# Layer 0's attention in a two-layer decoder kernel: two heads of each key group per unit, probabilities scaled before they are turned, values stationary, the out-projection between the last units

## The diff under test

Units of layer 0 now hold two heads of each key group (four heads still), A first, then S and W in turn for each query tile and pair of heads. Every score matmul alternates between the two halves of the partitions. The maximum is taken of the negated scores (a minimum), so that exp needs no negation, and each exp waits for its own row alone; this part also holds for layer 1. `coefs0` makes one over the sum, with the gate, on DVE ahead of the turning; POOL multiplies the four rows of probabilities by it in place. PE turns the scaled rows one turn of the loop later than before. Values are now the weights (64 columns, one half of the output partitions for each group) and 256 columns of probabilities (two heads) move; the S and W units and the compressed branch add up in one PSUM bank. So the output comes out turned: ACT's cast and DVE's subtraction make its high and low parts at once, and `mix`, its transposes and the additions fall away. The low part of w_out moves from DVE to POOL. The out-projection of query tile 0 runs in turns 13 and 14 of PE's loop, ahead of the last units' products. DVE's first two FFN low parts move behind the first norm. The FFN's second chunks wait for the last product with values and for the out-projection.

```diff
-        units0 = [(kind, qt, g) for kind in "ASW" for qt in range(2) for g in range(2)]
+        units0 = [("A", qt, jj) for qt in range(2) for jj in range(2)]
+        units0 += [(kind, qt, jj) for qt in range(2) for jj in range(2) for kind in "SW"]
+        N0, TURN, SUM = len(units0), 3, 4
...
-                    sp.wait_ge(tr[1]["pe"], 4)
+                    sp.wait_ge(at[0]["o"], N0)
...
+                if q == 1:
+                    sp.wait_ge(outp[0], 4)
...
+            for i, (_, qt, jj) in enumerate(units0):
+                pool.wait_ge(a["coef"], i + 1)
+                for s in range(4):
+                    p_rows = s_sb[:, i % 4, s, 0:P * (qt + 1)]
+                    nc.gpsimd.tensor_scalar(p_rows, p_rows, coef[:, i % 2, s:s + 1], 1.0, ALU.mult, ALU.mult)\
+                        .then_inc(a["scaled"], 1)
+                if i >= 4:
+                    k = i - 4
+                    pool.wait_ge(wo_hi_made, k + 1)
+                    nc.gpsimd.tensor_tensor(w_out_lo[:, k, :], w_out[:, k, :], w_out_hi[:, k, :].bitcast(F32),
+                                            ALU.subtract).then_inc(wo_lo_made, 1)
...
+            def exp_rows(a, i, wk):
+
+                for h in range(4):
+                    act.wait_ge(a["biased"], 4 * i + h + 1)
+                    nc.scalar.activation(s_sb[:, i % 4, h, 0:wk], s_sb[:, i % 4, h, 0:wk], ACT.Exp,
+                                         bias=mx[:, i % 2, h:h + 1], scale=-1.0,
+                                         accum_out=sums[:, i % 4, h:h + 1]).then_inc(a["exp"], 1)
...
+            def mix_hi0(i):
+
+                chunks, tok = group_place(i)
+                act.wait_ge(at[0]["o"], i + 1)
+                copy(xTh[:, chunks, tok], ps[6][:, 0:S].rearrange("p (j q) -> p j q", j=2)).then_inc(mix_hi_made, 1)
...
-            act.wait_ge(at[0]["scores"], len(units0))
-            act.wait_ge(cmp_pe, 4)
             ln_params(0, "l0_ln1_g", "l0_ln1_b")
-            mix_hi(0)
...
+                v.tensor_tensor_reduce(out=s_sb[:, i % 4, n, 0:wk], in0=src, in1=bias, scale=-SCALE, scalar=init,
+                                       op0=ALU.add, op1=ALU.min, accum_out=mx[:, i % 2, n:n + 1])\
+                    .then_inc(a["biased"], 1)
...
-                dve.wait_ge(a["biased"], 4 * (i + 1))
-                v.tensor_scalar(neg[:, i % 2, :], mx[:, i % 2, :], -1.0, None, ALU.mult).then_inc(a["negmax"], 1)
...
+            def coefs0(i):
+                a = at[0]
+                kind, qt, jj = units0[i]
+                dve.wait_ge(a["exp"], 4 * (i + 1))
+                if i >= 2:
+
+                    dve.wait_ge(a["scaled"], 4 * (i - 1))
+                cf = coef[:, i % 2, :]
+                if kind == "A":
...
-            lo_up(0, ffn_up_hi[0], 0, ffn_up_part(0, 0))
-            lo_up(0, ffn_up_hi[1], 1, ffn_up_part(0, 1))
-            mix_lo(2)
-            mix_lo(3)
             for tt in range(TT):
-                out_add(outp[0], lambda n: n + 1, tt)
+                out_add(outp[0], lambda n: n + 1, tt, OUT0_BANK)
                 layer_norm(0, x, tt)
+                if tt == 0:
+                    lo_up(0, ffn_up_hi[0], 0, ffn_up_part(0, 0))
+                    lo_up(0, ffn_up_hi[1], 1, ffn_up_part(0, 1))
...
+                keys = {"A": kaT, "S": ksT, "W": kwT}[kind]
+                for n in range(2):
+                    for g in range(2):
+                        r = slice(DH * g, DH * g + DH)
+                        q = (qaT if kind == "A" else qbT)[r, 2 * jj + n, qt * P:(qt + 1) * P]
+                        last = mm(ps[2 * (i % 2) + g][:, n * S:n * S + wk], q, keys[r, 0:wk], start=True, stop=True)
+                last.then_inc(a["scores"], 1)
...
+                pe.wait_ge(a["scaled"], 4 * (i + 1))
...
+                vals = {"A": va, "S": vs, "W": vw}[kind]
+                for kt in range(qt + 1):
+                    for g in range(2):
+                        r = slice(DH * g, DH * g + DH)
+                        last = mm(ps[6][r, 0:S], vals[:, kt, r], pT0[:, i % 2, g, kt * S:(kt + 1) * S],
+                                  start=(kt == 0 and kind != "W"), stop=(kt == qt and kind == "A"))
+                if kind == "W":
+                    pe.wait_ge(cmp_v, CMP_DONE["turned"])
+                    for g in range(2):
+                        r = slice(DH * g, DH * g + DH)
+                        last = mm(ps[6][r, 0:S], vc2[:, r], cP[:, qt, S * jj:S * (jj + 1)], start=False, stop=True)
+                last.then_inc(a["o"], 1)
...
+            def out_proj0(tt, half):
+
+                tok, cols = slice(tt * P, (tt + 1) * P), slice(half * HALF, (half + 1) * HALF)
+                pe.wait_ge(mix_lo_made, 8 if tt else 6)
+                pe.wait_ge(wo_lo_made, KD)
+                if tt == 0 and half:
+                    pe.wait_ge(at[0]["biased"], 4 * N0)
+                for k in range(KD):
+                    last = three(ps[OUT0_BANK[2 * tt + half]][:, :], xTh[:, k, tok], mixT_lo[:, k, tok],
+                                 w_out_hi[:, k, cols], w_out_lo[:, k, cols], k == 0, k == KD - 1)
+                last.then_inc(outp[0], 1)
...
+            for i in range(N0 + SUM):
+                if i < N0:
+                    scores0(i)
+                if TURN <= i < N0 + TURN:
+                    turn0(i - TURN)
+                if i >= SUM:
+                    values0(i - SUM)
                 if i in CMP_AT:
                     compressed(CMP_AT[i])
-                if i == n0 + 1:
-
-                    pe.wait_ge(at[0]["biased"], 4 * n0)
-                    pe.wait_ge(w_added, 2)
-                    pe.wait_ge(cmp_v, CMP_DONE["mixed0"])
-                    transposes(1, mix, 0)
-            out_proj(0, 0)
```

More of the change, by code:

```diff
@@ L313, in build @@
         at = [{n: sem(f"at{layer}_{n}") for n in (
-            "scores", "biased", "negmax", "sink_arg", "exp", "sink_exp", "pt", "pt_v", "pt_a", "o", "o_out")} for layer in range(2)]
+            "scores", "biased", "sink_arg", "exp", "sink_exp", "coef", "scaled", "pt", "pt_v", "pt_a", "o", "o_out")} for layer in range(2)]
         lnx = [{n: sem(f"ln{i}_{n}") for n in ("var", "sd", "x")} for i in range(4)]
@@ L683, in pt_copy @@
                 copy(pT[:, i % 2, 2:4, 0:nk, :], src).then_inc(a["pt_a"], 1)
[L685 to L690, removed]
+            for i in range(N0 + SUM):
+                if i < N0:
+                    exps0(i)
+                if TURN <= i < N0 + TURN:
+                    pt_copy0(i - TURN)
+                if i >= SUM and closes_group(i - SUM):
+                    mix_hi0(i - SUM)
+                if i == 2:
                     act.wait_ge(cmp_v, CMP_DONE["z"])
@@ new lines, in bias_scores @@
+            def bias_scores(a, units, i):
+                u = units[i]
+                wk = P * (u[1] + 1)
+                dve.wait_ge(a["scores"], i + 1)
+                if i >= 2:
+                    dve.wait_ge(a["exp"], 4 * (i - 1))
+                if i >= 4:
+                    dve.wait_ge(a["pt"], i - 3)
+                dve.wait_ge(ts_made, i + 1)
+                for s, h in enumerate(heads_of(u)):
+                    bias = ts8[:, i % 2, (h - 4 * u[2]) * wk:(h - 4 * u[2] + 1) * wk]
+                    src = ps[2 * (i % 2) + s // 2][:, (s % 2) * S:(s % 2) * S + wk]
+                    score_row(a, i, s, src, bias, 3e38, wk)
@@ L1203, in _ @@
+            CMP_AT = {1: 1, 3: 2, 4: 3, 5: 4, 7: 5, 8: 6}
+            for i in range(N0 + SUM):
+                if i < N0:
+                    bias_scores0(i)
+                if 1 <= i <= N0:
+                    coefs0(i - 1)
+                if TURN <= i < N0 + TURN:
+                    pt_copy0(i - TURN)
+                if i >= SUM and closes_group(i - SUM):
+                    mix_lo0(i - SUM)
                 if i in CMP_AT:
                     cmp_step(CMP_AT[i])
-                if 6 <= i < 6 + KD:
-                    dve.wait_ge(wo_hi_made, i - 5)
-                    low(w_out_lo[:, i - 6, :], w_out[:, i - 6, :], w_out_hi[:, i - 6, :]).then_inc(wo_lo_made, 1)
@@ L1627, in _, with scores0 @@
             pe.wait_ge(front_a, a_jobs(NF))
-            def scores(a, units, i):
-                kind, qt, g = units[i]
+            def scores0(i):
+                a = at[0]
+                kind, qt, jj = units0[i]
                 wk = P * (qt + 1)
@@ new lines, in values0 @@
+            def values0(i):
+                a = at[0]
+                kind, qt, jj = units0[i]
+                pe.wait_ge(a["pt_v"], i + 1)
+                pe.wait_ge(a["pt_a"], i + 1)
+                if group_of(i) and kind != "W":
+                    pe.wait_ge(mix_lo_made, group_of(i))
+                vals = {"A": va, "S": vs, "W": vw}[kind]
+                for kt in range(qt + 1):
+                    for g in range(2):
[8 more added lines that the diff above has]
+                last.then_inc(a["o"], 1)
@@ new lines, in scores @@
+            def scores(a, units, i):
```

(9 more changed lines are left out.)

275 lines of the change are left out of this document (123 added, 152 removed).

## What the kernel has to compute

```python
qa, ka, va, qb, kvb, gb = _split_cols(x @ w_in, W_IN0_SIZES)
out_a = banded_gqa(qa, ka, va, table_a, A_WINDOW, sinks)          # A: 8 heads, 2 key groups, sinks
out_b = g[:, :, 0] * o_cmp + g[:, :, 1] * o_slc + g[:, :, 2] * o_win   # B: 8 heads, 2 key groups, 3 gated branches
mix = jnp.concatenate([out_a, out_b], axis=-1)
x = layer_norm(ALPHA * x + mix @ w_out, ln1_g, ln1_b)
return layer_norm(ALPHA * x + swiglu(x, ffn_gate, ffn_up, ffn_down), ln2_g, ln2_b)
```

## The kernel as it stood

| | |
|---|---|
| median of 3 runs | 1320.68 us (1319.27 to 1322.82) |
| the profiled execution | 1320.82 us |
| its span | 1319.0 us |
| PE busy | 1191.4 us, 90% |
| DVE busy | 971.2 us, 74% |
| ACT busy | 745.0 us, 56% |
| POOL busy | 18.9 us, 1% |
| layer 0's attention, first score to last product with values | 70.3 to 157.9 us of the span |
| layer 0's out-projection | 158.8 to 186.3 us |
| layer 1's attention units | 439.3 to 473.8 us |

### One profiled run, no edit

How to read it: one execution, slowest core, us unless ns; L and a number is a source line. 1 busy time by engine, 2 the same in 40 slices (tenths; PEclk the granted TensorE clock), 3 DMA queues, 4 the chain that set the end, 5 groups by cost and what they waited for, 6 DMA issues and landing times.

```text
span 1319.0 us, 15972 instructions
## 1 busy us (share of the span) xinstructions
PE 1191.4 (90%) x5684; PEld 967.2 (73%) x5684; DVE 971.2 (74%) x1170; ACT 745.0 (56%) x849; POOL 18.9 (1%) x16
## 2 busy tenths in 40 slices
PE   6989999999979896799999999999899899898883
PEld 5978777888858664688788788778677677676762
DVE  4455754555445534788888898898899999999995
ACT  3343424343311422666766767667778687788781
POOL 0100000000001300000000000000000000000000
PEclk9975699999979896899999999999999999999997
DMA  9450035555370322568978978978989989899880
GB/s 360 142 224 1 33 128 207 233 233 233 154 287 1 128 89 73 193 272 331 398 308 331 403 302 331 401 302 335 401 336 391 423 339 388 349 421 386 340 343 34
DMA packets 43950, 348.95 MB, mean 265 GB/s; under 512 B 5265, under 2 KB 11761, under 8 KB 18417
## 3 DMA queue, kind: packets, MB, share of 16 engines
q1 hardware_dynamic: 38592, 334.93, 62.6%
q10 hardware_dynamic: 5296, 13.24, 2.8%
HBM read 347.08 MB, written 1.07 MB: 264 GB/s over the span
## 4 chain that ended last, share of the span: by engine, by line
PE 65%; DVE 19%; issue 8%; ACT 6%; DMA 2%; DVEq 0%; ACTq 0%; SPq 0%
PE ps L1571 14%; PE ps L1573 14%; PE ps L1572 14%; DVE gu_lo L990 9%; PE ps L1552 6%; DVE dn_lo L990 3%; PE ps L1671 2%; PE ps L1645 2%; PE ps L1773 2%; ACT moe_up_hi L627 2%; PE ps L1774 1%; DVE W L1460 1%; ACT moe_dn_hi L627 1%; PE ps L1657 1%; DMA dn<-in_l_exp_down 1%
## 5 line engine op out<-in xcount | busy, mean ns | idle before, releaser
L990 DVE TENSOR_TENSOR gu_lo<-gu,moe_up_hi 128x2048 fp32r<-128x2048 f32 x176 | 402.5, 2288 | 36.8 <-ACT moe_up_hi L627 36.4
L627 ACT CAST moe_up_hi<-gu 128x2048 fp32r<-128x2048 f32 x176 | 336.7, 1914 | 0.0
L990 DVE TENSOR_TENSOR dn_lo<-dn,moe_dn_hi 128x2048 fp32r<-128x2048 f32 x88 | 201.4, 2288 | 11.8 <-ACT moe_dn_hi L627 11.7
L1773 PE MATMUL ps<-moe_up_hi,xg_hi 128*128 128x512 f32 x352 | 146.8, 417 | 39.8 <-DVE gu_lo L990 36.0
L627 ACT CAST moe_dn_hi<-dn 128x2048 fp32r<-128x2048 f32 x88 | 168.9, 1920 | 9.5 <-PE ps L1573 7.9
L1571 PE MATMUL ps<-moe_up_hi,xg_hi 128*128 128x512 f32 x352 | 140.7, 400 | 10.0 <-DVE gu_lo L990 7.5
L1774 PE MATMUL ps<-gu_lo,xg_hi 128*128 128x512 f32 x352 | 140.6, 400 | 0.0
L1572 PE MATMUL ps<-gu_lo,xg_hi 128*128 128x512 f32 x352 | 138.3, 393 | 0.0
L1573 PE MATMUL ps<-moe_up_hi,xg_lo 128*128 128x512 f32 x352 | 138.3, 393 | 0.0
L627 ACT CAST hT_hi<-ps 128x256 fp32r<-128x256 f32 x66 | 24.6, 373 | 187.8 <-PE ps L1927 98.6
L1773 PEld LDWEIGHTS ps<-moe_up_hi,xg_hi 128*128 128x128 f32 x352 | 67.5, 192 | 74.5 <-DVE gu_lo L990 57.0
(11 more groups left out here) (269 smaller groups left out, 2077.6 us busy)
## 6 DMA issues: line engine op xcount, KB each, us to landing
gu<-in_l_exp_gate_up SPq DMA_DIRECT2D x88, 2048.0 KB, 12.1
dn<-in_l_exp_down SPq DMA_DIRECT2D x88, 1024.0 KB, 11.8
gu<-in_l_ffn_gate_up SPq DMA_DIRECT2D x11, 2048.0 KB, 9.3
dn<-in_l_ffn_down SPq DMA_DIRECT2D x11, 1024.0 KB, 4.7
W<-in_l_w_out ACTq DMA_DIRECT2D x2, 4096.0 KB, 17.3
W<-in_l_w_in SPq DMA_DIRECT2D x4, 1608.0 KB, 13.4
W<-in_l_w_cols SPq DMA_DIRECT2D x5, 1024.0 KB, 12.6
gu<-in_l_cmpk_w SPq DMA_DIRECT2D x1, 2048.0 KB, 18.1
```

Source lines behind the costliest of these rows:

```text
L627: return nc.scalar.copy(dst, src)
L990: return v.tensor_tensor(dst, src, hi.bitcast(F32), ALU.subtract)
L1773: mm(dst, x_both(k), high[h][:, k % 4 * HALF:(k % 4 + 1) * HALF], start=(k == 0), stop=False)
```

## Timing with the edit

The edit saved 1.6% of the run time.

Four runs of the changed kernel have a median of **1298.86 us** (1298.6 to 1302.3), four of the kernel before beside them 1320.43 us (1319.3 to 1322.8). The ratio is **0.984, 95% interval 0.983 to 0.986**: 21.6 us less, where 28.7 were forecast (1292, range 1283 to 1303). The profiled execution after has a span of 1297.2 us, 21.8 less than before.

The account below looks back on a forecast made before the run. Layer 0's attention was taken as bound by TensorE at half clock. From 1320.8 us, -22.7 - 3.3 gave 1294.8 (clock low until the out-projection) and -28.4 - 3.3 gave 1289.1 (back early); forecast the middle, 1292 us, range 1283 to 1303.

Parts of the forecast that it names:

- step (6): Layer 0's first norm: parameters land 7 us after issue, at 154.4; fourth out-projection block ends at 163.6, 22.7 us less.
- (1) Start: Layer 0's first units go no faster; w_out lands at 91.1, PE turns unit 3 at about 94.3 us.
- (2) Pairs: Layer 0's turns 7 to 13: paired scores and values 2.0 us per 256-key unit at half clock; together 32.4 us.
- no pairs: Rival: layer 0's value products do not overlap; gain only 10 to 12 us, 1309 us; chance 0.06.
- (3) POOL: POOL's scalings (0.42, 0.55 us) and w_out low parts end at 124.8, hidden by PE's 130.6 by 6 us.
- POOL is the bound: Rival: scalings near 1 us end POOL's work at 139, 9 us after PE: 1301 us; chance 0.12.
- (4) Clock: If layer 0's clock returns early, PE's turns shrink by half and POOL sets the out-projection's start, about 126.5.
- early variant: Clock back early in layer 0: out-projection from 126.5, first block 5.6 us, end at 157.9, 28.4 us less.
- (5) Out-projection: Layer 0's out-projection from 130.6: first block 7.2 us if the clock is low, second block ends 145.3, low part 147.9.
- late variant: Clock low until layer 0's out-projection: start at 130.6, end at 163.6, 22.7 us less.
- (7) Nothing: Work taken off DVE is worth nothing while PE leads; FFN low parts behind the norm end just before the fourth block.
- Layer 1: Layer 1's attention loop: each exp waits for its own row, 0.6 us less per unit, 3.3 us less (0 to 5).

Follow-up runs that it names:

- e4: Changed kernel with the key-group loop outermost in layer 0's scores and values, one half after the other: 1300.84 us, 0.986.
- e10: Changed kernel with POOL's scalings run twice, first by 1.0 and then by the coefficient: 1318.16 us, 0.997.
- e1: Changed kernel with the norm's parameters asked for in turn 12 of ACT's loop instead of behind the loop: 1288.13 us, 0.974.
- a0: Changed kernel as it is, run again in a later batch: 1299.87 us, 0.983.
- e7: Changed kernel with norm parameters asked for in turn 12, w_out's load alone on the DMA engines, and w_out's low parts on DVE: 1282.47 us, 0.971.
- e9: e7 with query tile 0's two out-projection blocks behind PE's loop instead of between its last turns: 1283.05 us, 0.970.
- e6: Kernel before with only the minima of negated scores and per-row exps, in both layers: 1312.9 us, 0.995; run a second time, 1308.99 us.
- e3: Changed kernel with norm parameters asked for in turn 12 and SP holding the FFN's first chunk until w_out has landed: 1286.48 us, 0.973.
- e5: Changed kernel with w_out's low parts back on DVE, POOL doing the scalings alone: 1297.92 us, 0.984.

## Review

### Why the prediction came out as it did

The mechanism and the sign were right and the time lay in the range. The size was not: 21.6 us instead of 28.7. Six of the 7 us missed are in step (6), and what the other steps missed nearly cancels.

**(1) Start.** Right. w_out landed at 90.4 (91.1 forecast), and PE turned unit 3 at 93.62 (94.3).

**(2) Pairs.** Right in each price: 1.97 us for eight value instructions at half clock (2.0), 1.08 at full (1.1), 1.07 and 0.60 for W's four (1.0). The rival *no pairs* is gone by these rows. The rule of the Trainium skill that was weighed for it (TensorE: Matmul & The Clock Gate, Part 3, The mechanism: a weight load overlaps running matmuls only where its group of input rows differs) does not hold in them: the value products use all 128 input rows, and the measured 1.97 us decides. The reason that I gave for scores, neighbours on different halves, is not the right one (e4).

**(3) POOL.** The prices lay near the range's lower end: 0.35 and 0.46 us against 0.42 and 0.55, for the 28 rows 11.6 us where the range was 11.3 to 17.2, and the low part 2.35. Yet "PE's 130.6 hides it, by 6 us" failed: the last low part ended at 127.78, 3 us later than forecast in spite of the cheaper scalings, since POOL waited for coefficients (3.10, 2.63 us), and PE was there first. PE waited 3.99 us. The rival *POOL is the bound* was right in what it named, though not in its price: not a scaling near 1 us, but the eight low parts of 2.35 us, 18.8 of POOL's 36 us from 91.5 to 127.8. e10 shows that nearly each further microsecond of POOL is paid.

**(4) Clock.** The early variant came true up to the out-projection: full from about 112 us. The start it gave, 126.5, was 127.9. What it left out is that PE would lose the clock again by waiting for POOL: behind the 3.99 us of rest the matmuls take 0.63 us each until 132.75 (0.39 at full clock), and the first block took 7.9 us rather than 5.6.

**(5) Out-projection.** 18.0 us from its start to the third block's (127.92 to 145.90), against 17.3 from 130.6 in the late variant. That variant had the low clock at this block, so its length was right, and the third block began between the two variants, 147.9 and about 142 (157.9 less the 15.7 us from there to the end).

**(6) Norm.** This step was too short. From the start of the third block to the last addition it had 15.7 us; the trace has 21.65. I let the parameters land 7 us after their issue; they took 9.6 and 10.2 beside the 2 MB chunk, so DVE stood 6.78 us rather than 3. Then came what was not in the sum: PE rested for the same 6.78 us and lost its clock. The turning of x took 1.97 us instead of 1.0, and the fourth block 7.1 us instead of 5.5 (160.4 to 167.5, where DVE's addition follows). Of the 6 us some 3.3 are the later landing and 2.7 this slower work. The last addition came at 167.55, where the early variant said 157.9 and the late one 163.6. e1 takes the cause away, and the same stretch takes 12.9 us, 8.3 less than in a0. The prediction named both transfers and their common moment of release; it undervalued what they do to each other.

**(7) Nothing.** The FFN's low parts behind the norm were hidden here (DVE waits 3.00 us for PE at 167.55), because the block was slow. In e1 and e7 they end 1.1 us before the block does, near the "just before" of the prediction. What was not foreseen is DVE's own slowing beside POOL's low parts (below).

**Layer 1.** 2.9 us less against 3.3, and the turnings of two units 6.24 us apart, where the earlier trace rows have 7.41. PE's timeline:

```profile
437.98 1.07 PE L1757 MATMUL ps<-cst,W 128*128 128x128 f32 x8 [0.55 <-ACT W L656]
...
444.22 1.06 PE L1757 MATMUL ps<-cst,W 128*128 128x128 f32 x8 [0.51 <-ACT W L656]
```

**What stays open.** How the 17.8 us of the stage divide among the pairs, the wider products and the turnings of `mix` that fell away: no run has the value products on one half, and only the weaving was taken out alone (e9). By how much the per-row exps help in layer 0, since the clock's course hides it. And what decides at which moment the clock falls: the same kernel (e6) kept it for 20 us in one execution and not in another.

### What to carry to other kernels

A load whose place is behind the loop is issued when the loop ends, and so are all others that wait for that: look up which of them start together and add up their bytes before a landing time is written down. A wait ahead of TensorE can cost twice, once as a wait and once as half clock in what follows (6.8 us of waiting, and 2.6 us more in the next 6.5 us of work). The out-projection shows it too: in the seven traces in which PE waited 3.3 to 5.2 us for POOL ahead of it, its first block had half clock at its start or, in e3, a microsecond later; in e5, e7 and e9, without that wait, the granted clock is 1.00. And work moved to an idle engine has to be summed from the moment at which its input is there, waits for its partners included: here the low parts, half of POOL's 38 us, could not begin before 91 us.

### What was not expected of the hardware

*DVE beside POOL.* The coefficients' product, a `tensor_tensor` of 128x4 on DVE, takes 0.16 us in four of eight turns, but 0.57 to 0.88 us in three in which POOL runs a low part beside it (0.34 in one beside a scaling), and one of 128x16 takes 1.61, 0.18 in e7. DVE's timeline of the changed kernel:

```profile
96.73 0.16 DVE L1136 TENSOR_TENSOR small<-small 128x4 f32<-128x4 f32 x1
...
99.87 0.88 DVE L1136 TENSOR_TENSOR small<-small 128x4 f32<-128x4 f32 x1
...
102.99 1.61 DVE L1244 TENSOR_TENSOR route<-route,small 128x16 f32<-128x16 f32 x1 [0.18 <-DVE route L1240]
```

POOL's low parts ran from 98.36 for 2.37 us and from 102.22 for 2.35 us: DVE's instructions end at 100.75 and 104.60, within 0.03 us of theirs. DVE's bias instructions of 128x128, with one input in PSUM, took 0.28 us each in the same 2.4 us, no more than elsewhere. In e7, where POOL has no such instruction, all coefficients take 0.16 or 0.17 us. The Trainium skill says the same (SBUF — State Buffer, section Who interferes with whom): operations of DVE that read two inputs from SBUF contend with GpSimd for a shared port. In this trace even a tiny one waits until POOL's whole instruction is done. PE waited 2.35 us for the compressed step at 105.37, where it waits 0.77 in e7.

It goes the other way, too. In e7 POOL's four scalings of 128x256 take 1.84 us, but 2.80 where DVE makes a low part beside them, and 2.90 at 121.23, beside another. The first case, in POOL's and in DVE's timeline of e7:

```profile
114.47 2.80 POOL L578 TENSOR_SCALAR W<-W,small 128x256 f32<-128x256 f32 x4 [2.83 <-DVE small L1135]
...
114.63 1.39 DVE L1030 TENSOR_TENSOR w_out_lo<-W,w_out_hi 128x1024 fp32r<-128x1024 f32 x1
```

*Halves.* Products on two halves of the output overlap as well as those on two halves of the input, with all 128 input rows in use (1.97 us for eight instructions of 256 columns at half clock), and in either of the two orders within a unit that were run (1.08 and 1.09 us at full clock in the changed kernel and e4).

*POOL's multiplication by a constant* alone is dearer than by a coefficient from SBUF and then by a constant: 0.83 us against 0.46 for 128x256 (e10).
